# A two-layer stream encoder on eight cores: where copies, squares, combinations and loads stand in the engines' orders

### Which function is being tuned?

```python
for l in range(DEPTH):
    h = rms_norm(x, pre_g)
    q, k, v, g_a, p_in, g_b, s_u, s_v, g_c = split(h @ w_in)
    # y_a: per head, softmax(q1 k1^T) - lam * softmax(q2 k2^T), times v, chunk-causal, then RMSNorm
    # y_b: trailing means over 2, 4, 8, 16 frames, minus the frame, then a linear map per group
    # y_c: gelu(u) * (W_s LayerNorm(gelu(v)) + b) on blocks of 128 positions
    branch = einsum('bsnw,nwd->bsnd', stack([y_a, y_b, y_c]) * silu(stack([g_a, g_b, g_c])), w_branch)
    merged = sum(sigmoid(h @ w_merge + b_merge) * branch, over the three branches)
    x = x + rms_norm(merged @ w_out, post_g)
```

### What was edited?

Five edits, all of order; no operation is added or left out.

- `COMBINE`, the row of a head's last block: part 3 comes 2 items after the block instead of 5, part 5 comes 5 instead of 6, part 6 comes 7 instead of 8.
- Start of layer 0 on PE: transposes of tiles 0 and 1, V of tiles 0 and 1, and only then transposes of tiles 2 and 3, V 2, transposes 4, V 3, and so on.
- Start of layer 0 on ACT: the copy of tile 0 follows the squares of tile 1, and the copy of tile 1 those of tile 2; tiles 3 and 4 are then squared in a row.
- Layer 1 on ACT: copy 8, squares 14, copy 9, squares 15, copy 10, and so on.
- POOL, last tile of each output projection: the first of the two loads ahead of `out_rstd`, the second behind it.

```diff
-                                 (1, 1, 2, 5, 5, 6, 8))[_n % 4]):
+                                 (1, 1, 2, 2, 5, 5, 7))[_n % 4]):
...
-            for t in range(3):
+            for t in range(2):
                 tr(l, t, 6 + t % 2)
             for t in range(NT):
                 v_tile(t)
-                if t + 3 < NT:
-                    tr(l, t + 3, 6 + (t + 3) % 2)
+                if t == 1:
+                    tr(l, 2, 6)
+                if 1 <= t < NT - 2:
+                    tr(l, t + 2, 6 + t % 2)
...
             for t in range(16):
                 x_squares(l, t)
-                if t >= 2:
+                if t in (1, 2):
+                    tr_out(l, t - 1)
+                elif t >= 4:
                     tr_out(l, t - 2)
             tr_out(l, 14)
             tr_out(l, 15)
         else:
             for t in range(8, 16):
                 tr_out(l, t)
+                if t < 10:
+                    x_squares(l, t + 6)
...
-            if hf == 1 and l + 1 < L:
-                x_squares(l + 1, 14)
-                x_squares(l + 1, 15)
...
                 if tl > 0:
                     add_lower(l, t - 1)
+                if tl == 7:
+                    load()
                 out_rstd(l, t)
                 if tl == 7:
-                    load()
                     load()
```

### What did one profiled run look like?

How to read it: one execution, slowest core, us unless ns; L and a number is a source line. 1 busy time by engine, 2 the same in 40 slices (tenths; PEclk the granted TensorE clock), 3 DMA queues, 4 the chain that set the end, 5 groups by cost and what they waited for, 6 DMA issues and landing times.

```text
span 1461.0 us, 25687 instructions; the slowest of 8 cores (1455.8 to 1461.0 us)
## 1 busy us (share of the span) xinstructions
PE 1374.7 (94%) x8586; PEld 682.1 (47%) x8736; DVE 720.0 (49%) x1089; ACT 654.1 (45%) x920; POOL 482.5 (33%) x554
## 2 busy tenths in 40 slices
PE   4999989899999999999979999988999999999997
PEld 2545555544444444444444455554444444444443
DVE  3526666685742225333461466666776322252225
ACT  5547767644332223333442577775543322222222
POOL 2301110145453335443540001111464433453335
PEclk9999999999999999999989999999999999999999
DMA  8500101203234352643330001101033243465442
GB/s 242 122 16 16 30 4 28 52 1 59 37 59 82 65 76 48 112 83 62 59 65 15 16 16 30 30 11 42 6 53 66 40 90 65 70 169 98 90 65 116
DMA packets 23854, 88.05 MB, mean 60 GB/s; under 512 B 2480, under 2 KB 11184, under 8 KB 17840
## 3 DMA queue, kind: packets, MB, share of 16 engines
q0 software_dynamic: 17104, 65.62, 26.6%
q1 hardware_dynamic: 6336, 19.99, 3.9%
q10 hardware_dynamic: 288, 0.79, 0.2%
HBM read 143.62 MB, written 8.39 MB: 104 GB/s over the span
## 4 chain that ended last, share of the span: by engine, by line
PE 76%; DVE 8%; issue 7%; POOL 4%; ACT 3%; DMA 2%; DVEq 0%; POOLq 0%; SPq 0%; ACTq 0%
PE PS L487 22%; PE PS L251 16%; PE PS L505 11%; PE PS L258 7%; PE PS L377 6%; PE PS L323 5%; PE PS L357 3%; PE PS L523 3%; ACT PTB L594 2%; DMA X<-x 1%; POOL X L1018 1%; POOL OR L1051 1%; DVE OT L960 1%; POOL ST L1006 1%; PE PS L271 1%
## 5 line engine op out<-in xcount | busy, mean ns | idle before, releaser
L487 PE MATMUL PS<-HT,RING 128*128 128x512 bf16 x1505 | 339.9, 379 | 3.7 <-DMA RING<-w_c 2.1
L594 ACT ACTIVATE PTB<-PS 128x1024 bf16<-128x1024 f32 (+1 forms) x320 | 267.4, 894 | 110.6 <-PE PS L357 63.3
L942 DVE TENSOR_TENSOR M<-PS,GT 128x512 f32<-128x512 f32 x192 | 132.5, 691 | 326.5 <-PE PS L505 229.0
L251 PE MATMUL PS<-HT,RING 128*128 128x512 bf16 x1251 | 281.1, 379 | 1.5
L666 ACT ACTIVATE GT<-PS,VPP 128x512 bf16<-128x512 f32 x192 | 131.4, 686 | 320.8 <-PE PS L487 320.8
L487 PEld LDWEIGHTS PS<-HT,RING 128*128 128x128 bf16 x1536 | 149.7, 98 | 181.3 <-issue 2.3
L251 PEld LDWEIGHTS PS<-HT,RING 128*128 128x128 bf16 x1280 | 123.8, 98 | 143.0
L1089 POOL TENSOR_TENSOR M<-M 128x512 f32<-128x512 f32 x64 | 80.6, 1260 | 248.0 <-DVE M L942 248.0
L377 PE MATMUL PS<-VA,PTB 128*128 128x130 bf16 x2176 | 152.2, 221 | 0.1
L377 PEld LDWEIGHTS PS<-VA,PTB 128*128 128x128 bf16 x2176 | 123.9, 98 | 41.1 <-issue 38.2
L323 PE MATMUL PS<-HT,RING 128*128 128x512 bf16 x462 | 119.4, 379 | 4.2 <-DVE YA L785 1.3
(11 more groups left out here) (99 smaller groups left out, 1513.7 us busy)
## 6 DMA issues: line engine op xcount, KB each, us to landing
RING<-w_c POOLq DMA_DIRECT2D x32, 1152.0 KB, 10.0
RING<-w_in_p POOLq DMA_DIRECT2D x14, 1024.0 KB, 9.6
X<-x SPq DMA_DIRECT2D x16, 512.0 KB, 12.8
RING<-w_out_p POOLq DMA_DIRECT2D x8, 1024.0 KB, 11.5
y<-X SPq DMA_DIRECT2D x15, 512.0 KB, 2.6
RING<-w_in_p POOLq DMA_DIRECT2D x8, 512.0 KB, 5.3
POSTG<-post_g_rep SPq DMA_DIRECT2D x2, 512.0 KB, 9.9
PREG<-pre_g_rep ACTq DMA_DIRECT2D x1, 512.0 KB, 6.3
```

The source lines that it names most:

```text
L251: ins = pe.matmul(out=PS[:, b, :], lhsT=W[:, k, col0:col0 + 128], rhs=HT[:, k, tb * 512:(tb + 1) * 512], start=(k == 0), stop=(k == 7))
L487: ins = pe.matmul(out=PS[:, b, :], lhsT=W[:, (n * 8 + k) * 128:(n * 8 + k + 1) * 128], rhs=HT[:, k, tb * 512:(tb + 1) * 512], start=(k == ...
L594: drain(act.activation(out=M.PTB[:, g % 4, :, c0:512], in_=PS[:, b - 1:b + 1, c0:512], func=AF.Exp, scale=0.125), b)
L942: drain(dve.tensor_tensor(out=(M.M0, M.M1, M.M1)[n][:], in0=PS[:, b, :], in1=M.GT[:, n, :], op=ALU.mult), b)
```

### How long did it take before?

| | |
|---|---|
| median of 3 runs | 1463.32 us (1462.84 to 1463.69) |
| the profiled execution | 1462.14 us |
| its span, slowest core (core 0) | 1461.0 us |
| spans of cores 0 to 7 | 1461.0, 1457.2, 1456.1, 1460.2, 1455.8, 1460.6, 1460.3, 1457.2 us |
| PE matmuls | 1374.7 us busy, 94% of the span |
| DVE, ACT, POOL | 720.0, 654.1, 482.5 us busy |
| chain that ended last | PE 76%, DVE 8%, issue 7%, POOL 4%, ACT 3%, DMA 2% |
| mean granted clock of PE | 0.994 to 0.996 on all cores |

### What was expected?

TensorE was taken as the bound, its matmuls busy 94% of the span, so edits pay only where it idles or runs slowly. Terms 2.9 + 5.8 + 1.4 + 4.2 = 14.3 us took 1463.32 to 1449.0, range 1443.8 to 1455.

### Faster or slower?

New time over old: 0.9896, so faster.

The changed kernel takes 1447.85 us (median of 4 runs, 1446.66 to 1448.73), the kernel before 1463.32. The ratio is 0.9896, with a 95% interval of 0.988 to 0.9911. The forecast was 1449.0, in a range of 1443.8 to 1455.0. The profiled execution took 1448.73 us, with a span of 1447.7; its slowest cores are 1 and 5, and the spans run from 1442.0 to 1447.7 us.

The account below looks back on a forecast made before the run.

Parts of the forecast that it names:

- A: Start of layer 0: V of tiles 0 and 1 no longer stand behind tile 2's transposes; 2.9 us gained.
- B: Start of layer 1: TensorE's 7.3 us wait for a copy becomes 2.9; 4.4 us plus 1.4 from the clock, 5.8.
- C: Channel block's load ahead of the last tile's root: issued 1.2 us earlier, 1.4 us gained, bounds 0 and 2.1.
- D: Attention, where a head follows another: bank 7 freed in time, 0.70 us each, six times, 4.2 us (2.7 to 7.9).
- Those waits were for x from memory and stay: Start of layer 0: waits ahead of tile 2's transposes (3.63 us) remain, but V 0 and V 1 no longer follow them.
- the clock's part: Start of layer 1: 2.8 us lost to the low clock; between none and all of it stays lost, middle taken.
- The trap: Moved load: a GpSimd DMA can't write descriptors while VectorE holds the shared port; 2.5 us longer, C a 1.1 loss.
- the pacing by copies: Rival, start of layer 0: the chain of squares to transposes paces V tiles, A gives nothing; 1451.9 us, chance 0.15.
- the full loss to exponentials: Rival, attention: exponentials or the banks of the sums take the wait over, D is 0; 1453.2 us, chance 0.12.
- the held load: Rival: POOL's issue ahead of the root is held by DVE for 0.85 us; 1450.7 us, chance 0.04.
- the low clock through the V stages: Rival: alternating stops keep the clock at 1.2 GHz through both V stages, slower; 14 such tiles give 1479.5, chance 0.03.
- the clock falls for as long as before: Rival: the clock falls as before in B and V 1 starts low in A; 1452.1 us, chance 0.10.

Follow-up runs that it names:

- part A alone: The kernel before with only the start of layer 0 reordered, on both engines (TensorE and ACT); 1461.74 us, ratio 0.9993.
- TensorE's half of part A: The kernel before with only TensorE's new order at the start of layer 0, ACT's order unchanged; 1464.12 us against 1464.19, ratio 1.0001.

### Why the prediction came out

The time was forecast within 1.2 us and the mechanism of each part was seen, but two of the four terms were clearly mis-sized, in opposite directions, and a third a little.

| part | forecast | alone on the chip | in the stretches of the changed kernel |
|---|---|---|---|
| A, start | 2.9 | 1.0 (-0.4 to 2.3) | 1.1 in the mean; the latest start is 0.7 later |
| B, layer 1 | 5.8 | 5.4 (3.5 to 7.3) | 4.9 |
| C, load | 1.4 | 2.2 (0.9 to 3.7) | 0.9 in the mean, 2.0 where the wait was |
| D, combination | 4.2 | 7.5 (5.4 to 9.5) | 3.4 + 3.2, without core 5's fall of the clock |
| sum | 14.3 | 16.1 | 15.5 measured |

- **A, mis-sized: the step from one core to the time.** For core 0 the sequence was right: V 0 behind tile 1's transposes at low clock, a wait of 0.7 us (measured 0.80) for copy 2, V 2 some 7.8 us after tile 1's transposes start (measured 7.5 on core 5). The failing step is "Those waits were for x from memory and stay", taken as a fixed 19.06 us. Before, V 0 came behind tile 2, whose transposes start at 20.6 to 24.5 us in all the profiles with the old start; now it comes behind tile 1, whose transposes start at 14.6 to 22.5 us in those with the new one. They scatter as widely with the old one (13.8 to 21.4), but there tile 2 came after them. V 2 is earlier by 2 to 3 us in the mean, less 0.45 for a set of transposes. The slowest core, which sets the time, is drawn from a wider spread: from the kernel before to part A alone, over the executions that the ratios rest on, the mean of the cores' spans falls by 1.7 us and the slowest one by 1.05. The cores' spans scatter by 2.6 us (standard deviation) where they scattered by 2.1. Worked out on each core of the profile of before as it was for core 0, the gain is 1.2 to 3.3 us, and the slowest span falls from 1461.0 to 1459.1: an estimate of 1.9 us for the term, which could have been had before any run. Why tile 1 comes so unevenly stays open.
- **B, right in mechanism and close in size.** The stop is 2.94 us (2.9), two tiles are won, and the clock's part lay between its bounds: nothing where it stays up (middle 510.6), 1.7 us where it fell for 3.4 us (512.2), 2.9 where it fell for 6.8 (513.5). One step missed without a price. I had noted that DVE's scalings keep their starts. Counted from the transposes of tile 8, tile 11's starts after 7.18 us instead of 5.95, but it still ended 1.05 us ahead of copy 10.
- **C, right in mechanism, sized low.** The issue comes 1289.43 - 1288.22 = 1.21 us after the start of `add_lower`, before 1302.02 - 1299.49 = 2.53, and the landing took 12.1 instead of 12.9, so 2.1 us and not 1.4 were won. The first issue took 0.63 us, beside an addition of DVE, and nothing held it. The trap in the Trainium skill's SBUF — State Buffer, section "SBUF: two separate sides", is told of an operation of VectorE in a two-port mode, such as a copy. What stands beside the moved load is an addition, so these runs do not test it.
- **D, mis-sized: the term of 0.70 us per head.** The first piece was right. The exit came in time, the exponentials took part of the wait over (0.80 of 1.32), and the 0.2 us at the banks were won: 0.65 us behind the first weighted sums, where 0.70 was forecast. I stopped counting there. What stood behind the same chain of exits later in the head moved too: 0.94 us for each of the first two heads and about 1.5 for the third, 1.1 in the mean.
- **The rivals.** Neither the pacing by copies, nor the full loss to exponentials, nor the held load, nor the low clock through the V stages came about. That the clock falls for as long as before came true on one core, 5, beside a second fall that the forecast did not have: in 95.3 to 98.7 the clock was granted at 0.50, behind the first waits of attention, and attention 0 took 197.9 instead of 196.5. Core 5 and core 1, whose start took 95.5 us, set that execution's time.

That the total came out closer than its terms is luck of the signs: 1.9 too much in A against 0.8 and 3.3 too little in C and D.

### What carries over to other kernels?

When a stage waits for data from memory, read its start on every core before pricing a new order: the gain that counts is that of the slowest core, and an order that leans on another transfer draws another worst case. When a stall in a repeating schedule is removed, follow the same instructions to the next repeat: the neighbours that wait on the same exits move as well, and at each of them the engine that takes over the bound has to be priced anew. A releaser that the trace names can be a later update of the same semaphore: check it against the count that the kernel waits for. A stop that can't be shortened at its releaser can be filled from the independent work behind it; here that also kept TensorE's clock up.

### What did the runs show of the hardware?

The granted clock fell to 0.50 after stops of TensorE far shorter than the 7.3 us. Behind the 2.9 us stop it fell on six of the eight cores of the changed kernel for 3.4 us, on one for 6.8, on one not at all. It also fell behind waits of 2.0 to 2.8 us for a channel block (at 1309 to 1316 us on one core each in four of the profiles, where the rest of the kernel took 450.7 to 451.4 us instead of about 448.8). Other cores waited as long there, 2.09 us in the kernel before and 2.19 in the run with TensorE's half of part A, without a fall: the length of the stop does not decide by itself. And it fell at the first waits of attention, a stop of 1.08 us after a thin stretch (core 5 of the changed kernel; two cores with part A alone and three with TensorE's half, where each such fall made the attention 1.2 to 1.3 us longer). Windows of that core:

```profile
93.00:95.30 2.30, 1.11 (x17) 0.83 (x18) 0.00 (x0) 2.24 (x4) 0.00 (x0) 1.00 0.00 0
95.30:98.70 3.40, 3.40 (x16) 1.17 (x16) 0.56 (x1) 0.32 (x1) 0.00 (x0) 0.50 0.02 5
```

TensorE had been busy for 1.11 of the 2.30 us ahead of the fall. It then worked through 3.40 us at the low level, of 1.2 GHz. The Trainium skill, TensorE: Matmul & The Clock Gate, part 1, has the clock drop behind idle time; here it also dropped behind a stretch that was about half busy, and the row decides.
